# Two shapes of fp32 product on TensorE: the decay products of a forgetting attention, and the order of an output gate's products

## What was changed

`sel` and `ccum` are now filled on all 128 rows: `sel` is copied from the identity on 128 rows (rows 8 to 127 of its 8 columns are zero), and `ccum` is set to zero on all rows before its first 8 are written. The decay products then hold and stream 128 rows. The output gate takes its three banks at the start, makes its six products of 128 rows, then its six of 32 rows; each bank is reported full after its second product of 32 rows.

```diff
-                    ins = pe.matmul(score_bank(n)[:, c:c + nk], sel[0:NFH, i, :], ccum[0:NFH, 0:nk],
+                    ins = pe.matmul(score_bank(n)[:, c:c + nk], sel[:, i, :], ccum[:, 0:nk],
                                     start=False, stop=True)
...
             for j in range(3):
                 begin(f"g2_{j}")
-                for a in range(2):
-                    i = 2 * j + a
-                    o = bank_of(f"g2_{j}")[:, a * S:(a + 1) * S]
-                    pe.matmul(o, rw_g2[:, i * P:(i + 1) * P], lora[:, 1, :], start=True, stop=False)
-                    ins = pe.matmul(o, rw_g2[0:32, MW + i * P:MW + (i + 1) * P], lora[0:32, 2, :], start=False, stop=True)
-                ins.then_inc(unit_done, 1)
+            for i in range(NT):
+                pe.matmul(bank_of(f"g2_{i // 2}")[:, i % 2 * S:(i % 2 + 1) * S], rw_g2[:, i * P:(i + 1) * P], lora[:, 1, :],
+                          start=(i % 2 == 0), stop=False)
+            for i in range(NT):
+                ins = pe.matmul(bank_of(f"g2_{i // 2}")[:, i % 2 * S:(i % 2 + 1) * S], rw_g2[0:32, MW + i * P:MW + (i + 1) * P],
+                                lora[0:32, 2, :], start=False, stop=(i % 2 == 1))
+                if i % 2:
+                    ins.then_inc(unit_done, 1)
...
-        dve.tensor_copy(sel[0:NFH], ident[0:NFH, 0:NFH].unsqueeze(2).to_broadcast((NFH, NFH, P))).then_inc(tick(own), 1)
+        dve.tensor_copy(sel, ident[:, 0:NFH].unsqueeze(2).to_broadcast((P, NFH, P))).then_inc(tick(own), 1)
+        dve.memset(ccum, 0.0).then_inc(tick(own), 1)
```

## The program it belongs to

```python
g = jax.nn.sigmoid(zg) @ g2          # zg: (256, 160), g2: (160, 768)
...
out = (y + bonus.reshape(B, S, MIX_WIDTH)) * g.astype(jnp.float32)
```

```python
log_f = jax.nn.log_sigmoid((f_logit + b_f).astype(jnp.float32))
c = jnp.cumsum(log_f, axis=1).transpose(0, 2, 1)
...
s = jnp.einsum('bhqd,bhkd->bhqk', qi, k).astype(jnp.float32)
s = s + ci[..., None] - c[:, :, None, :]
s = jnp.where(k_pos[None, :] <= q_pos[:, None], s, -jnp.inf)
p = jax.nn.softmax(s, axis=-1).astype(v.dtype)
```

## The kernel as it stood

| what | value |
|---|---|
| median of 3 runs | 1214.39 us (1203.34 to 1217.73) |
| span of the profiled execution | 1211.4 us |
| PE busy, share of the span | 1159.3 us, 96% |
| PE weight loads busy | 1068.1 us, 88% |
| VectorE / ScalarE busy | 755.8 us (62%) / 603.6 us (50%) |
| PE's share of the chain that ended last | 84% |
| mean granted TensorE clock | 0.983 |
| PE busy from 890 to 955 us (the heads of the forgetting attention) | 65.00 of 65.00 us |
| PE busy from 425.3 to 433.8 us (output gate and what follows) | 8.50 of 8.50 us |

### Its profile

The page is one execution under the profiler, slowest core; times in us unless marked ns, Lnnn a source line. Parts: engine busy times, 40 slices in busy tenths (PEclk is TensorE's granted clock), DMA queues, the critical chain, the costliest instruction groups (busy, mean ns, idle before and its releaser), DMA issues.

```text
span 1211.4 us, 23131 instructions
## 1 busy us (share of the span) xinstructions
PE 1159.3 (96%) x9822; PEld 1068.1 (88%) x9822; DVE 755.8 (62%) x1285; ACT 603.6 (50%) x1023; POOL 27.1 (2%) x38
## 2 busy tenths in 40 slices
PE   5999989999999999999999999999999998999997
PEld 5999878999988978897799998889999987999985
DVE  5555755767645668766666665466744566767644
ACT  5656654544534673434344444355357654544533
POOL 0000000000000010330000000000000000000000
PEclk9999999999999998999899999999999999999999
DMA  9833214867654532001487665646553444776651
GB/s 268 238 105 106 70 55 121 238 190 194 200 184 155 174 105 104 2 4 55 122 229 207 176 197 185 201 129 193 175 174 108 136 140 119 195 200 186 207 180 63
DMA packets 222689, 184.43 MB, mean 152 GB/s; under 512 B 19394, under 2 KB 208080, under 8 KB 222460
## 3 DMA queue, kind: packets, MB, share of 16 engines
q1 hardware_dynamic: 221386, 181.50, 50.1%
q10 hardware_dynamic: 1202, 1.47, 0.3%
HBM read 181.90 MB, written 1.05 MB: 151 GB/s over the span
## 4 chain that ended last, share of the span: by engine, by line
PE 84%; DVE 7%; ACT 4%; DMA 2%; issue 1%; SPq 1%; ACTq 0%; DVEq 0%
PE bank L828 23%; PE bank L829 23%; PE bank L830 23%; DVE w_lo L2165 2%; PE bank L1371 1%; PE bank L1131 1%; ACT w_hi L1681 1%; PE bank L1347 1%; PE bank L1142 1%; DMA ring<-in_w_ffn_in 1%; PE bank L1355 1%; DMA ring<-in_nsa_w_in 1%; PE bank L993 1%; SPq L772 1%; PE bank L997 1%
## 5 line engine op out<-in xcount | busy, mean ns | idle before, releaser
L2165 DVE TENSOR_TENSOR w_lo<-ring,w_hi 128x1024 fp32r<-128x1024 f32 x326 | 379.7, 1205 | 246.4 <-ACT w_hi L1681 246.2
L1681 ACT ACTIVATE w_hi<-ring 128x1024 fp32r<-128x1024 f32 x326 | 323.6, 1042 | 395.7 <-PE bank L830 378.9
L828 PE MATMUL bank<-act_pair,w_hi 128*128 128x256 f32 (+1 forms) x1512 | 426.4, 282 | 5.4 <-issue 3.6
L829 PE MATMUL bank<-act_pair,w_hi 128*128 128x256 f32 (+1 forms) x1512 | 422.5, 279 | 0.0
L830 PE MATMUL bank<-act_pair,w_lo 128*128 128x256 f32 (+1 forms) x1512 | 422.4, 279 | 0.0
L828 PEld LDWEIGHTS bank<-act_pair,w_hi 128*128 128x128 f32 (+1 forms) x1512 | 286.2, 189 | 9.9 <-issue 7.2
L829 PEld LDWEIGHTS bank<-act_pair,w_hi 128*128 128x128 f32 (+1 forms) x1512 | 285.3, 189 | 0.3
L830 PEld LDWEIGHTS bank<-act_pair,w_lo 128*128 128x128 f32 (+1 forms) x1512 | 285.2, 189 | 0.2
L828 PE MATMUL bank<-w_hi,act_pair 128*128 128x256 f32 (+1 forms) x448 | 140.0, 312 | 5.4 <-DVE act_pair L2147 2.2
L829 PE MATMUL bank<-w_lo,act_pair 128*128 128x256 f32 (+1 forms) x448 | 137.0, 306 | 0.0
L830 PE MATMUL bank<-w_hi,act_pair 128*128 128x256 f32 (+1 forms) x448 | 136.9, 305 | 0.0
(11 more groups left out here) (315 smaller groups left out, 1222.2 us busy)
## 6 DMA issues: line engine op xcount, KB each, us to landing
ring<-in_w_ffn_in SPq DMA_DIRECT2D x88, 512.0 KB, 5.1
ring<-in_w_in SPq DMA_DIRECT2D x28, 1024.0 KB, 5.3
ring<-in_w_ffn_out SPq DMA_DIRECT2D x22, 1024.0 KB, 4.8
ring<-in_rw_w_in SPq DMA_DIRECT2D x11, 1024.0 KB, 5.3
ring<-in_w_gate SPq DMA_DIRECT2D x22, 512.0 KB, 4.0
ring<-in_w_up SPq DMA_DIRECT2D x22, 512.0 KB, 5.3
ring<-in_w_down SPq DMA_DIRECT2D x11, 1024.0 KB, 4.9
ring<-in_w_o SPq DMA_DIRECT2D x8, 1024.0 KB, 4.9
```

The lines of the kernel that those rows point to most:

```text
L828: pe.matmul(o, ahl[0], bhl[0], start=first, stop=False)
L829: pe.matmul(o, ahl[0], bhl[1], start=False, stop=False)
L1681: act.activation(w_hi[:, (m % SPLITS) * SLOT + lo:(m % SPLITS) * SLOT + hi], ring[:, r * SLOT + lo:r * SLOT + hi], copy).then_inc(tick(own ...
L2165: dve.tensor_tensor(w_lo[:, c], ring[:, r * SLOT + lo:r * SLOT + hi], w_hi[:, c].bitcast(F32), ALU.subtract).then_inc(tick(own, "lo_ready" ...
```

## A guess before measuring

The prediction took TensorE to bound the kernel in the heads and around the output gate; 5.3 us from the heads and 1.7 us from the gate made 7.0 us, giving 1207.5 us, range 1198 to 1216 us.

## Timing with the edit

New time over old: 0.9962, so close to no change.

| | before | after |
|---|---|---|
| median of 20 runs | 1212.58 us (1203.34 to 1217.73) | 1207.3 us (1200.14 to 1211.81) |
| span of the profiled execution | 1211.4 us | 1207.0 us |
| PE busy | 1159.3 us | 1151.7 us |
| mean granted clock, profiled execution | 0.983 | 0.982 |

The ratio after to before is 0.9962, with a 95% interval of 0.9945 to 0.9979. So the change gains 4.6 us, between 2.5 and 6.7 us, within the 2% that count as no change. Forecast were a gain of 7.0 us, counted from the earlier median of 1214.39 us, and a time of 1207.5 us.

What follows compares the result with a forecast made beforehand.

Steps and rivals of the forecast that it cites:

- the two terms of the sum: Eight heads of the forgetting attention, 5.3 us saved, and the output gate, 1.7 us saved; together 7.0 us, 0.6%.
- The main cause: Heads of the forgetting attention: decay products without switches between row counts save 0.66 us a head, 5.3 us over 8 heads.
- The cost of the padding: Decay products: zero rows cost no columns; fuller copy and clearing of ccum on VectorE cost a few tenths us off path.
- Its banks were free already, so I expect no new wait: Output gate: its banks were free before the change, so regrouping its products should bring no new wait.
- All of it is on TensorE's path: Heads and output gate: the whole saving, 7.0 us or 0.6%, was claimed to lie on TensorE's path.
- The gate's own term: Output gate: 24 instructions go from 7.42 us to 5.7 us, two switches of 0.2 us left, saving 1.7 us.
- The prediction's milder rival: Part of the gain ends in waits for the split weights, leaving the time near 1211 us; no separate chance given.
- a mere risk: TensorE's granted clock: a denser stretch draws some 30 us at half clock, losing 15 us against 7 gained, about 1222 us.

## Review

### Why the time came out right, partly by luck, and one of the two terms of the sum did not

**The direction: right. The time: right within 0.2 us, partly by luck.** Forecast were 1207.5 us and 7.0 us gained, all of it from switches of TensorE between products that hold 128 rows and products that hold fewer. Measured were 1207.3 us and a ratio of 0.9962, which is 4.6 us (2.5 to 6.7 us), so the forecast gain lies just above the interval. The time fits so well because the forecast counted from a median of 1214.39 us over 3 runs, and the median over 20 runs is 1212.58 us: two errors of about 2 us, one in the gain and one in the base, met.

**The main cause: the 128-row decay products in the eight heads.** The prediction gave them 5.3 us, 0.66 us a head. The traces before and after show 5.5 us, 0.69 us a head: the first head began 1.25 us later than before, and the product behind the last one 4.26 us earlier. With this part alone the kernel took 1203.41 us, a ratio of 0.9925 (0.9888 to 0.9961), so it carries the whole gain: 5.5 us from the heads and nothing that can be shown from the gate stand against the measured 4.6 us (2.5 to 6.7 us). That the switch costs and not the low row count is seen in the gate: twelve instructions of 32 rows in a row took 2.78 us, twelve of 128 rows 2.68 us, so a product, which is two instructions, took 0.45 us of them, while in the old alternating order each product took 0.63 us. That two products add to the same place one behind the other is not what costs either, as in the heads they still do. TensorE was busy throughout the stage of the heads and waited for no engine, before and after, so each saved tenth moved the end.

The Trainium skill, page "TensorEngine Tiling (Array Packing)", section "Key Properties", says that changing the tiling mode, not just the tile, drains the TensorE. The traces agree with it, if a product of 8 or 32 rows counts as another mode than one of 128, which no run here shows by itself: at each change from 8 or 32 rows to 128 or back the weight load stood idle, for 0.33 us behind products of 256 columns and for 0.12 us behind those of 128 columns, and in the heads with 128 rows throughout it is never idle for more than 0.03 us.

**The cost of the padding: right.** Zero rows were said to cost no columns. A pair of the padded products of 128 columns starts 0.22 us ahead of its successor, like the 128-row products beside it. The fuller copy on VectorE takes 0.69 us instead of 0.68 us and the clearing 0.27 us, some 55 us ahead of the first head, and no engine waits for either.

**The step that failed: "Its banks were free already, so I expect no new wait", and with it "All of it is on TensorE's path".** The gate's own term was mis-sized only a little: 1.7 us forecast, 1.96 us measured (7.42 to 5.46 us). But none of it gets past the next product whose input another engine makes. The prediction looked at the banks, and its window of a busy TensorE ended at 433.8 us; that product stands at 439.91 us. It sums the squares of the RWKV-7 layer's scaled keys for their norms, and VectorE and ScalarE have these squares ready 14.6 to 14.8 us after the gate began, with the gate at 7.4 us as with the gate at 5.5 us. TensorE had waited 0.38 us there before; that small wait was the sign that a saving ahead of it has only so far to go. After the change it waits 2.54 us. With the gate's new order alone the kernel took 1214.7 us, a ratio of 1.0008 (0.9981 to 1.0035), and the sums started 14.79 us after the gate's start. The prediction's milder rival had the right kind of loss, a wait that takes part of the gain, but it named waits for the split weights, and the wait that grew by 2.2 us is that for the squares.

**What was told as a mere risk came true in small: the granted clock.** The prediction put it down as the way to a slower kernel, with 15 us lost to a denser stretch at half the clock. The denser heads did not bring it: with them alone the mean clock over 8 executions was 0.9856, with the whole change it was 0.9819 over 20. In the profile after, TensorE ran at 1.2 GHz for 3.4 us from 439.0 us on, directly behind the longer wait, and the key norms' twelve instructions took 4.44 us instead of 2.75 us; later it ran at 1.2 GHz for 10.2 us instead of 6.8 us. With the gate's new order alone the mean clock over 12 executions was 0.9810, before the change it was 0.9847 over 31; the difference is 1213 us x 0.0037 x 2, some 9 us more at the lower level, which would lose half of that, 4.5 us. This is an estimate, and more than the kernel's ratio of 1.0008 shows (at most 4.2 us by its interval), so it says the direction and not the size. A kernel with the keys scaled earlier, which takes the wait away, had the gate's whole 1.92 us at the key norms, and in its trace lost it within 42 us of the gate's start to such a stretch. Its ratio was 0.9987 (0.9963 to 1.001), against 0.9986 (0.9958 to 1.0013) with the keys earlier and the gate in its old order; the intervals are too wide to show 1.92 us either way.

**What stays open.** That the shorter gate makes the clock fall longer is argued from eight traces and the mean clocks, and why it would is not settled. The wait at the key norms can't be all of it: with five extra products ahead of the gate TensorE did not idle, and the clock fell from 430.9 us on for 6.8 us all the same. Nor do the timed runs tell whether the gate's order costs anything. The heads alone came out 3.9 us below the whole change by their medians, in different comparisons whose intervals overlap. And single executions differ by as much as was to be explained: two kernels with the same program around the gate, before the change and with the heads alone, were 1.56 us apart 42 us behind the gate's start.

### What to carry to other kernels

Where short and full-height products alternate on a busy TensorE, pad the short one with zero rows, or group products by their row count: each switch cost 0.1 us at 128 columns and 0.2 us at 256 columns here, and the rows themselves nothing. Before a saving is added to the sum, go on from it along TensorE's program to the next product whose input another engine makes; if there is even a small wait (0.38 us here), that engine's chain, and not TensorE, sets when the stage behind starts. A forecast that meets the time can still have a wrong term in it, so check each term in the traces. To tell whether a saving arrives, measure the distance from the changed place to several instructions behind it in both traces; the time of the whole kernel was too coarse for 2 us in 1213 us.

### What the runs showed of the hardware

A VectorE instruction that falls into a GpSimd one can stand until that is done. With the gate in its new order and the keys scaled first, VectorE's subtraction of 128x512 took 3.46 us instead of the 0.69 us of the kernel before; the GpSimd instruction beside it ended at 433.07 + 3.45 = 436.52 us, and VectorE's at 437.07 us. The timelines of GpSimd and of VectorE:

```profile
433.07 3.45 POOL L795 TENSOR_TENSOR arena<-arena 128x1536 f32<-128x1536 f32 x1 [431.42 <-DVE arena L2579]
```

```profile
433.61 3.46 DVE L2518 TENSOR_TENSOR zdelta<-zshift 128x512 f32<-128x512 f32 x1
437.11 0.88 DVE L2523 SCALAR_TENSOR_TENSOR arena<-zdelta,vec,zshift 128x256 f32<-128x256 f32 x2
```

and VectorE in the kernel before, where the same subtraction comes behind its wait for ScalarE:

```profile
432.54 2.36 DVE L2165 TENSOR_TENSOR w_lo<-ring,w_hi 128x1024 fp32r<-128x1024 f32 x2 [3.29 <-ACT w_hi L1681]
434.94 0.69 DVE L2515 TENSOR_TENSOR zdelta<-zshift 128x512 f32<-128x512 f32 x1
```

with GpSimd beside it:

```profile
428.75 3.45 POOL L795 TENSOR_TENSOR arena<-arena 128x1536 f32<-128x1536 f32 x1 [427.10 <-DVE arena L2576]
```

There GpSimd's instruction ran from 428.75 to 432.20 us, and VectorE waited from 429.25 to 432.54 us for ScalarE, so the collision was hidden and came out only when that wait was removed. The Trainium skill, page "SBUF — State Buffer", section "SBUF: two separate sides", says that the port pair which the two engines share is an exclusive lock for the whole instruction, and that a VectorE instruction with two SBUF inputs takes it as well, against a GpSimd instruction that reads SBUF. The traces agree with it: 0.69 us of work that began 0.54 us behind the start of the GpSimd instruction ended 0.55 us behind its end.

The granted clock goes to its lower level also while TensorE has no idle time at all: in the windows from 25 to 50 us behind the gate's start it was busy for 25.00 of 25.00 us in each of the eight traces, and the mean clock there was between 0.80 and 0.93, which is full speed but for 3.4 to 10.2 us at 1.2 GHz. With the keys scaled first, TensorE's last idle time over 0.1 us before that fall had ended 44 us ahead of it with the gate's new order and 48 us ahead with the old.
